# SSD and mLSTM group-norm sums with additions on GpSimd, two SSD convolutions two and three stages later, and another order of the vector loads, x's first squares and the last output halves

**Profile.** How to read it: one execution, slowest core, us unless ns; L and a number is a source line. 1 busy time by engine, 2 the same in 40 slices (tenths; PEclk the granted TensorE clock), 3 DMA queues, 4 the chain that set the end, 5 groups by cost and what they waited for, 6 DMA issues and landing times.

```text
span 3537.1 us, 45070 instructions
## 1 busy us (share of the span) xinstructions
PE 3501.2 (99%) x18484; PEld 2915.6 (82%) x18484; DVE 2223.4 (63%) x2155; ACT 1601.7 (45%) x1768; POOL 599.3 (17%) x531
## 2 busy tenths in 40 slices
PE   9999999999999999999999999999999999999998
PEld 7777888888888778888888878888888888888886
DVE  5666646464656577656464658866576575875676
ACT  5555333333344565333333346543444444563554
POOL 1221000000000220000000001650000079640540
PEclk9999999999999999999999999999999999999999
DMA  6344555555555344555555545455444454445443
GB/s 221 145 163 166 189 190 186 185 189 190 187 181 188 134 171 168 185 190 190 187 185 187 202 155 188 173 189 186 148 155 149 161 185 174 147 158 183 163 159 142
DMA packets 90031, 618.45 MB, mean 175 GB/s; under 512 B 10272, under 2 KB 12576, under 8 KB 16640
## 3 DMA queue, kind: packets, MB, share of 16 engines
q1 hardware_dynamic: 84096, 601.99, 47.6%
q0 software_dynamic: 3168, 11.41, 1.0%
q10 hardware_dynamic: 2592, 2.55, 0.2%
HBM read 613.75 MB, written 2.10 MB: 174 GB/s over the span
## 4 chain that ended last, share of the span: by engine, by line
PE 96%; DVE 2%; DMA 1%; ACT 1%; issue 0%; SPq 0%; DVEq 0%; ACTq 0%
PE ps L2347 28%; PE ps L2349 14%; PE ps L2307 8%; PE ps L2306 8%; PE ps L2305 8%; PE ps L2405 3%; PE ps L2444 2%; PE ps L2766 2%; PE ps L2767 2%; PE ps L2768 2%; PE ps L2445 2%; PE ps L2446 2%; PE ps L2381 2%; PE ps L2382 2%; PE ps L2383 2%; PE ps L2407 1%
## 5 line engine op out<-in xcount | busy, mean ns | idle before, releaser
L2347 PE MATMUL ps<-act,whi 128*128 128x512 f32 x4384 | 1552.1, 396 | 2.4 <-DVE wlo L1400 2.1
L1400 DVE TENSOR_TENSOR wlo<-raw,whi 128x2048 fp32r<-128x2048 f32 x404 | 940.6, 2347 | 467.4 <-ACT whi L942 447.5
L2349 PE MATMUL ps<-act,wlo 128*128 128x256 f32 x4384 | 1234.1, 282 | 0.0
L2347 PEld LDWEIGHTS ps<-act,whi 128*128 128x128 f32 x4384 | 824.7, 188 | 203.5 <-issue 8.9
L942 ACT ACTIVATE whi<-raw 128x2048 fp32r<-128x2048 f32 x358 | 683.6, 1913 | 619.2 <-DMA raw<-in_w_down 307.5
L2349 PEld LDWEIGHTS ps<-act,wlo 128*128 128x128 f32 x4384 | 823.3, 188 | 0.5
L834 ACT ACTIVATE whi<-raw 128x2048 fp32r<-128x2048 f32 x211 | 402.8, 1913 | 300.1 <-DMA raw<-in_o_w_in 112.9
L1407 DVE TENSOR_TENSOR wlo<-raw,whi 128x2048 fp32r<-128x2048 f32 x165 | 390.1, 2368 | 158.4 <-ACT whi L834 158.4
L2305 PE MATMUL ps<-whi,act 128*128 128x512 f32 x1152 | 455.7, 396 | 0.0
L2306 PE MATMUL ps<-wlo,act 128*128 128x512 f32 x1152 | 455.2, 395 | 0.0
L2307 PE MATMUL ps<-whi,act 128*128 128x512 f32 x1152 | 455.1, 395 | 0.0
(11 more groups left out here) (415 smaller groups left out, 4516.7 us busy)
## 6 DMA issues: line engine op xcount, KB each, us to landing
raw<-in_w_up SPq DMA_DIRECT2D x128, 1024.0 KB, 4.8
raw<-in_w_down SPq DMA_DIRECT2D x128, 1024.0 KB, 4.8
raw<-in_o_w_in SPq DMA_DIRECT2D x80, 1024.0 KB, 4.8
raw<-in_e_w_in SPq DMA_DIRECT2D x64, 1024.0 KB, 4.8
raw<-in_w_in SPq DMA_DIRECT2D x60, 1024.0 KB, 4.8
raw<-in_w_o SPq DMA_DIRECT2D x32, 1024.0 KB, 4.8
raw<-in_e_w_out SPq DMA_DIRECT2D x32, 1024.0 KB, 4.8
raw<-in_o_w_out SPq DMA_DIRECT2D x32, 1024.0 KB, 4.8
```

Source lines behind the costliest of these rows:

```text
L1400: dve.tensor_tensor(wlo[:, slot, :], raw[:, slot, :], whi[:, slot, :].bitcast(F32), ALU.subtract).then_inc(sem("lo_ready"), 1)
L2347: pe.matmul(ps[:, b + f, :], whi[:, slot, w], a[:, kt, :, :].rearrange("p a t -> p (a t)"), start=(kt == 0), stop=False)
L2349: ins = pe.matmul(ps[:, b + f, S:2 * S], wlo[:, slot, w], a[:, kt, 0, :], start=False, stop=(kt == KT - 1))
```

**Starting point.**

| what | value |
|---|---|
| time, median of 3 runs (lowest to highest) | 3536.93 us (3535.75 to 3537.15) |
| profiled execution, its own time | 3538.89 us |
| its span | 3537.1 us |
| mean granted TensorE clock, share of full speed | 0.997 |
| TensorE matmul busy | 3501.2 us (99%) |
| TensorE weight load busy | 2915.6 us (82%) |
| VectorE busy | 2223.4 us (63%) |
| ScalarE busy | 1601.7 us (45%) |
| GpSimd busy | 599.3 us (17%) |
| chain that ended last, share of TensorE | 96% |

**Computes.**

```python
def rmsnorm_2(x, w):
    xf = x.astype(jnp.float32)
    y = xf * lax.rsqrt(jnp.mean(xf * xf, axis=-1, keepdims=True) + EPS)
    return (y * w.astype(jnp.float32)).astype(x.dtype)

# lru_mlstm_layer, 4 heads of width 512
h = rmsnorm_2(jnp.transpose(h, (0, 2, 1, 3)), m_norm)
...
# ssd_layer, 8 groups of width 512
z, xbc, dt = jnp.split(u, [D_INNER, D_INNER + SSD_CONV_DIM], axis=-1)
xbc = jax.nn.silu(causal_conv(xbc, conv_w, conv_b))
xs, bm, cm = jnp.split(xbc, [D_INNER, D_INNER + SSD_GROUPS * SSD_STATE], axis=-1)
...
y = ssd_scan(xh, dt.reshape(bn, s, SSD_GROUPS, SSD_HPG), a, bm, cm)
y = y + d_skip * xh
y = y.reshape(bn, s, D_INNER).astype(x.dtype) * jax.nn.silu(z)
y = rmsnorm_2(y.reshape(bn, s, SSD_GROUPS, D_INNER // SSD_GROUPS),
            gnorm.reshape(SSD_GROUPS, D_INNER // SSD_GROUPS)).reshape(bn, s, D_INNER)
return y @ w_out
```

**Change tried.**

- The four matmuls of a norm sum become one: GpSimd adds the two halves of `squares` (128x512), then the two halves of that into `osum` (128x256), and one matmul with ones sums `osum`. This holds for the four mLSTM heads and for SSD groups 0, 1, 2, 4, 5 and 7; groups 3 and 6 keep four matmuls. In an SSD stage the sum is issued after the base products instead of before them.
- Convolution pairs 8 and 9 move from the stage before the SSD stages into SSD stages 1 and 2; all waits on the counts of convolutions follow the new order.
- The load of the vectors is split: the first 16 columns first, the rest after the second part of x. The squares of x in the first stage run at steps 9 and 11 instead of 2 and 7, and what follows them one or two steps later.
- The second token half of block 0 is computed second in the last stage instead of fourth.

```diff
 
+        CONV_SEQ = [0, 1, 2, 3, 4, 5, 6, 7, 10, 11, 12, 13, 8, 14, 15, 9] + list(range(16, 24))
+
+        def conv_past(n):
+
+            return CONV_SEQ.index(n) + 1 if n >= 0 else 0
+
+        def room_past(n):
+
+            return conv_past(n - 2 if n < 10 else -1 if n < 16 else n - 8)
+
         def z_tiles(m):
...
 
-        OUT_ORDER = [(0, 0), (0, 1), (0, 2), (1, 0), (0, 3), (1, 1), (1, 2), (1, 3)]
+        OUT_ORDER = [(0, 0), (1, 0), (0, 1), (0, 2), (0, 3), (1, 1), (1, 2), (1, 3)]
 
...
                     pool.wait_ge(sem("evacuated"), ssd_G0[(n - 10) // 2] + n % 2 + 1)
-                wait(pool, sem("cv_out"), n - 1)
+                wait(pool, sem("cv_out"), room_past(n))
                 convolve(src, room, tap, "o_conv", ft, 48, sem("cv"))
...
 
+            def y_adds(g):
+
+                pool.wait_ge(sem("s_sq"), g + 1)
+                own.then(pool.tensor_tensor(squares[:, 0:2 * S], squares[:, 0:2 * S], squares[:, 2 * S:4 * S], ALU.add))
+                wait(pool, sem("s_ss"), g)
+                pool.tensor_tensor(osum[:, :], squares[:, 0:S], squares[:, S:2 * S], ALU.add).then_inc(sem("s_add"), 1)
+
             def gate_pair(n):
...
                 room, sig = conv_room(n)
-                pool.wait_ge(sem("cv"), n + 1)
-                pool.wait_ge(sem("cv_sig"), n + 1)
+                pool.wait_ge(sem("cv"), conv_past(n))
+                pool.wait_ge(sem("cv_sig"), conv_past(n))
                 pool.tensor_tensor(src, room, sig, ALU.mult).then_inc(sem("cv_out"), 1)
...
                                    ).then_inc(sem("gain_row"), 16)
-                if s["kind"] == "ssd_out":
-                    pool.wait_ge(sem("gain_row"), 32)
-                    for p in range(3):
-                        pool.wait_ge(sem("x_sq1"), p + 1)
-                        cols = slice(512 * p, 512 * p + 512)
-                        pool.tensor_tensor(x[:, 1, cols], x[:, 1, cols], gain_row[:, cols], ALU.mult
-                                           ).then_inc(sem("out_gained"), 1)
                 if s.get("pre") == "xl":
...
                 if s.get("pre") == "x":
-                    for n in range(10):
+                    for n in range(8):
                         conv_pair(n)
...
                             gate_pair(n - 1)
-                    gate_pair(9)
+                    gate_pair(7)
+                if s["kind"] == "ssd_out":
+                    y_adds(s["g"])
+                    pool.wait_ge(sem("gain_row"), 32)
+                    for p in range(3):
+                        pool.wait_ge(sem("x_sq1"), p + 1)
+                        cols = slice(512 * p, 512 * p + 512)
+                        pool.tensor_tensor(x[:, 1, cols], x[:, 1, cols], gain_row[:, cols], ALU.mult
+                                           ).then_inc(sem("out_gained"), 1)
+                if s["kind"] == "e_mix":
+                    for h in range(M_H):
+                        pool.wait_ge(sem("m_sq"), h + 1)
+                        own.then(pool.tensor_tensor(squares[:, 0:2 * S], squares[:, 0:2 * S], squares[:, 2 * S:4 * S],
+                                                    ALU.add))
+                        wait(pool, sem("m_ss"), h)
+                        pool.tensor_tensor(osum[:, :], squares[:, 0:S], squares[:, S:2 * S], ALU.add
+                                           ).then_inc(sem("m_add"), 1)
                 if s["kind"] == "ssd":
...
                     conv_pair(11 + 2 * g)
+                    if g in (1, 2):
+                        conv_pair(7 + g)
                     gate_pair(10 + 2 * g)
                     gate_pair(11 + 2 * g)
+                    if g in (1, 2):
+                        gate_pair(7 + g)
                     for m in (2 * g, 2 * g + 1):
+                        if m % 2 and g not in (3, 6):
+                            y_adds(g)
                         pool.wait_ge(sem("z_sig"), m + 1)
...
                 room, sig = conv_room(n)
-                act.wait_ge(sem("cv"), n + 1)
-                wait(act, sem("cv_out"), n - 1)
+                act.wait_ge(sem("cv"), conv_past(n))
+                wait(act, sem("cv_out"), room_past(n))
                 act.activation(sig, room, ACT.Sigmoid).then_inc(sem("cv_sig"), 1)
...
                 act.wait_ge(sem("y_normed"), g + 1)
-                act.wait_ge(sem("cv_out"), min(10 + 2 * g + 2, 10 + 2 * (N_G - 1)))
+                act.wait_ge(sem("cv_out"), conv_past(min(11 + 2 * g, 23)))
                 act.activation(act1[:, 4 * (g % 4):4 * (g % 4) + 4, 0, :], bigf.rearrange("p (a t) -> p a t", a=4),
...
                 if k == "load":
-                    act.dma_start(columns[:, :], A["vectors"]).then_inc(sem("columns_in"), 16)
+                    act.dma_start(columns[:, 0:KT], A["vectors"][:, 0:KT]).then_inc(sem("gain_in"), 16)
                     act.wait_ge(sem("const"), 2)
...
                     act.wait_ge(sem("const"), 2)
-                    act.wait_ge(sem("columns_in"), 16)
+                    act.wait_ge(sem("gain_in"), 16)
                     X0 = T["x_low"] - (6 if l else 0)
...
                     if l == 0:
+                        act.wait_ge(sem("x_dma1"), 32)
+                        act.dma_start(columns[:, KT:n_rows], A["vectors"][:, KT:n_rows]).then_inc(sem("columns_in"), 16)
                         turned_high(0, s["turned"], X0)
...
                             turned_high(t - 1 if t == 6 else 7, s["turned"], X0)
-                        if l == 0 and t in (2, 7):
-                            th = t // 7
+                        if t == 14:
+                            act.wait_ge(sem("columns_in"), 16)
+                        if l == 0 and t in (9, 11):
+                            th = t // 11
                             act.activation(junk[:, th, :], x[:, th, :], ACT.Square, accum_out=ss[:, th, 0:1]).then_inc(sem("x_sq"), 1)
-                        if t == 13:
+                        if t == 14:
                             row_scale()
...
                         conv_sigmoid(7)
-                    if g == 1:
-                        y_squares(0)
-                        conv_sigmoid(11)
                     high_unit(u + 3)
-                    if g == 1:
-                        z_sigmoid(0)
-                        z_sigmoid(1)
-                    elif ended:
+                    if ended:
                         z_sigmoid(2 * g - 1)
...
                         y_high(g - 1)
-                    if g == 0:
-                        conv_sigmoid(8)
                     high_unit(u + 6)
...
                     decay_exps(g, 0)
-                    if g == 0:
-                        conv_sigmoid(9)
                     high_unit(u + 8)
...
                     conv_sigmoid(10 + 2 * g)
-                    if g:
-                        conv_sigmoid(11 + 2 * g)
-                        z_sigmoid(2 * g)
+                    conv_sigmoid(11 + 2 * g)
+                    if g in (1, 2):
+                        conv_sigmoid(7 + g)
+                    z_sigmoid(2 * g)
                 if k == "ssd_out":
...
                 dve.wait_ge(sem("d_cols"), 1)
+                wait(dve, sem("s_add"), g - sum(n < g for n in (3, 6)))
                 dve.wait_ge(sem("s_cb"), g + 1)
...
                         dve.wait_ge(sem("const_dma"), 16 * N_CONST)
-                    dve.wait_ge(sem("columns_in"), 16)
+                    dve.wait_ge(sem("gain_in"), 16)
                     X0 = T["x_low"] - (6 if l else 0)
...
                             turned_low(5 if t == 7 else 7, s["turned"], X0)
-                        if t == 12:
+                        if t == 13:
+                            dve.wait_ge(sem("columns_in"), 16)
                             dve.wait_ge(sem("x_sq"), T["x_sq"])
...
                             rope_gains()
-                        if t == 14:
+                        if t == 15:
                             row_scales()
...
                 pe.wait_ge(sem("d_cols"), 1)
-                pe.wait_ge(sem("cv_out"), 10 + 2 * g if g else 7)
+                pe.wait_ge(sem("cv_out"), max(conv_past(9 + 2 * g), conv_past(6 + g // 2)) if g else conv_past(6))
                 wait(pe, sem("s_g"), g)
...
 
-                pe.wait_ge(sem("s_sq"), g + 1)
-                for f in range(4):
-                    ins = pe.matmul(ps[:, 7, 0:S], ones[:, :], squares[:, f * S:f * S + S],
-                                    start=(f == 0), stop=(f == 3))
+                if g in (3, 6):
+                    pe.wait_ge(sem("s_sq"), g + 1)
+                    for f in range(4):
+                        ins = pe.matmul(ps[:, 7, 0:S], ones[:, :], squares[:, f * S:f * S + S],
+                                        start=(f == 0), stop=(f == 3))
+                else:
+                    pe.wait_ge(sem("s_add"), g + 1 - sum(n < g for n in (3, 6)))
+                    ins = pe.matmul(ps[:, 7, 0:S], ones[:, :], osum[:, :], start=True, stop=True)
```

(9 more changed lines are left out.)

**Forecast.** The prediction took TensorE, busy 99% of the span, as the bound where the change acts: 3536.9 - 12.9 (removed matmuls) - 0.9 (wait for wlo) = 3523.1 us, predicted as 3523 us, range 3519 to 3529.

**Effect.** Run time stayed within half a per cent, down by 0.37%.

The changed kernel takes 3523.31 us (median of six runs, 3522.02 to 3525.38) beside 3537.04 us for the kernel before, 13.7 us less: ratio 0.9963, 95% interval 0.995 to 0.9975. The forecast was 3523 us.

What follows compares the result with a forecast made beforehand.

Steps and rivals of the forecast that it cites:

- Removed matmuls: Six SSD and four mLSTM norm sums fall from eight matmul records to two, 0.215 us each: 12.9 us removed.
- No new wait for GpSimd: SSD sums: GpSimd's additions, an estimated 4.2 us, are ready before TensorE wants the sum; no new wait counted.
- The convolutions lie off the path: SSD stages: GpSimd spent 8.6 us on a pair, then idled 12.73 us, so a third pair fits the gap.
- The tail: Last half blocks: the other order gives TensorE work on weights already split, removing the 0.9 us wait for wlo.
- The start counted as nothing: First microseconds: split vector load and later squares of x were counted as nothing, though they may shift either way.

**Why the forecast held, and where it did not.**

The kernel became 13.7 us faster, from 3537.0 to 3523.3 us. The main cause is the matmul work taken off TensorE: the sums of ten norms went from eight matmul records to two. Two steps of the forecast were wrong in opposite directions, so that its sum of 3523.1 us is in part luck.

**Removed matmuls: right, and the main cause.** TensorE was said to be the bound, so that ten sums cut from eight matmul records to two would give 12.9 us. With the additions alone, for nine sums, the kernel took 3526.9 us instead of 3538.0, and the traces gave 1.32 us for each sum, where 1.29 had been worked out. In the changed kernel the eight sums outside stages 2 and 3 gave 4.4 us (mLSTM, where TensorE also waited 0.5 us for `rstd`; 5.0 to 5.4 in the three other kernels with these sums), about 1.4 us (stage 1) and 3.8 us (stages 5 to 7): 9.6 us.

**No new wait for GpSimd: one of the two steps that failed.** The forecast took a convolution pair as 8.6 us, let it fit into a gap of 12.7 us, and counted no wait for the additions. The two moved pairs, one ahead of the base products of stage 2 and one ahead of those of stage 3, took 18.0 us each (3038.16 to 3056.20 and 3093.00 to 3111.04). Two multiplications by a tap, 1.1 us in a quiet stretch, took 6.0 us while VectorE split weights (GpSimd, then VectorE, in the changed kernel):

```profile
3038.16 6.03 POOL L689 TENSOR_SCALAR wide<-wide_a,columns 128x256 f32<-128x256 f32 x2
3038.90 4.48 DVE L1427 TENSOR_TENSOR wlo<-raw,whi 128x2048 fp32r<-128x2048 f32 x2
```

That fits what the Trainium skill says ("SBUF — State Buffer", "SBUF: two separate sides"): a VectorE operation with two SBUF inputs and a GpSimd operation that reads SBUF take a shared port pair in turn, each for its whole instruction. ScalarE, which works in order, then waited 4.75 us with the pair's sigmoid and, after two weight units, 3.35 us for a GpSimd product that came late behind the pair. So the squares started 0.8 us ahead of TensorE's base products instead of 7.3 us, and TensorE waited 1.1 us for `osum` in each of stages 2 and 3. Behind that it waited 0.4 us more in either stretch for split weights. Both stretches became longer than before, by 0.75 and 0.73 us, where 1.3 us less had been forecast for each: 4.1 us off. The size of the additions was not at fault: both together took 2.3 us in stage 2, where 4.2 had been estimated, and with the convolutions in their old place the same two sums gave 1.45 and 1.29 us and no wait for `osum`. With four matmuls put back in these two stages of the changed kernel, they took 0.7 us less than with additions.

**The convolutions lie off the path: wrong the other way.** Moving two pairs into SSD stages 1 and 2 was said to change no time. In fact TensorE of the kernel before waited 3.0 us in stage 1 for the gating of pairs 10 and 11, which stood behind these two on GpSimd. The wait is listed as "issue" because the gate multiplication was not named as the releaser. Behind it 3.4 us at half clock followed. With the convolutions moved alone, and ScalarE's order with them, the kernel went from 3538.0 to 3533.0 us; stage 1 lost 5.3 us of its 58.8. This gain of 5.3 us and the 4.1 us above nearly cancel, and smaller misses (0.7 us in the mLSTM heads, 0.6 us at the start) take most of the rest. That the forecast was within 0.2 us of the measured time is luck to this extent.

**The tail: right.** The other order of the last half blocks was to remove a wait of 0.9 us for split weights; that stretch is 1.0 us shorter, and the wait is gone. It took 28.3 to 28.4 us in the three kernels with the new order and 29.4 to 29.5 us in the three with the old one.

**The start counted as nothing: roughly right in the trace, its size open.** ScalarE now waits for the second part of x before it touches the first part, so the first weight matmul starts at 15.6 us instead of 12.2. The squares of x no longer hold up the high parts near 29 us (a wait of 2.4 us before), and at 54 us only 0.6 us is left of the delay. The changed kernel with the old start was 3.7 us ahead at that matmul in its trace, partly by an earlier x and with no slow clock near 30 us, and took 3521.4 us. What the new start costs on average stays open.

**Luck in one profile.** The norm ahead of the SSD layer ran without a slow clock in the profile of the changed kernel alone; the profiles of the other five kernels all have 3.4 or 6.8 us of it there, though TensorE waits about as long, 3.5 to 3.7 us in all six. Two of the five contain the convolutions, the additions and the new last order as well, so these 1.4 us of the 15.1 between the two spans are most likely chance and no effect of the change; the medians differ by 13.7.

**What to carry to other kernels.**

On a kernel whose matmul engine is busy 99% of the time, count the records that an edit takes away and multiply by their pitch in the queue; here that gave 1.29 us a sum and 1.32 were measured. Before trusting a gap on a helper engine, price the moved work beside its neighbours, not in a quiet stretch, and follow the in-order queue behind it to the next thing that the main engine asks for. A wait listed as "issue" in front of a product that needs a helper's output deserves a look at when that helper ends: here it was worth more than any single sum.

**What the runs showed of the hardware.**

A float32 matmul over 256 columns stands as two records 0.215 us apart; four of them against ones take 1.72 us, one 0.43 us.

In SSD stage 1 a standstill of 3.0 to 3.4 us was followed by 3.4 us at the 1.2 GHz level in both kernels that had it, and the four without it had no slow clock there. In the norm ahead of the SSD layer a wait of 3.5 to 3.7 us brought 0, 3.4 or 6.8 us of the lower level from run to run.

The same stretch of pure product work at full clock, 2304 to 2493 us, took 189.03 us in four profiles and 186.66 us in two (convolutions alone, and four matmuls back for groups 1 and 2), the additional time spread evenly over the matmuls. The edits don't sort these profiles, so single spans differ by 2.4 us for a reason that no run here shows. The kernel before and the changed kernel are both among the four.
